# State-space tables: more product ticks inside the long doublings of each table group

**Trace summary.** The page is one execution under the profiler, slowest core; times in us unless marked ns, Lnnn a source line. Parts: engine busy times, 40 slices in busy tenths (PEclk is TensorE's granted clock), DMA queues, the critical chain, the costliest instruction groups (busy, mean ns, idle before and its releaser), DMA issues. The chain is left out here.

```text
span 2691.3 us, 30988 instructions
## 1 busy us (share of the span) xinstructions
PE 2407.5 (89%) x12028; PEld 1998.5 (74%) x12028; DVE 1639.2 (61%) x2371; ACT 1082.1 (40%) x1481; POOL 109.9 (4%) x181
## 2 busy tenths in 40 slices
PE   6997878999997788999999889888999889889996
PEld 5886657777776678777777768776778778777875
DVE  4445675556884355558999774645945554547754
ACT  4443444444332654453333642223543222234443
POOL 0000001001000001000000100001010000010100
PEclk9999989999998899999999999999999899989998
DMA  5566325657676235856565632239683322257753
GB/s 196 199 216 229 127 93 191 245 200 225 223 257 253 96 115 200 303 185 230 181 211 163 225 125 94 93 108 342 205 303 120 101 90 91 79 197 265 253 183 110
DMA packets 228099, 492.71 MB, mean 183 GB/s; under 512 B 16272, under 2 KB 57729, under 8 KB 222577
## 3 DMA queue, kind: packets, MB, share of 16 engines
q1 hardware_dynamic: 205872, 378.73, 42.2%
q0 software_dynamic: 22080, 112.00, 11.2%
HBM read 428.22 MB, written 62.46 MB: 182 GB/s over the span
## 5 line engine op out<-in xcount | busy, mean ns | idle before, releaser
L156 DVE TENSOR_TENSOR mm_lo<-mm_raw,mm_hi 128x1024 fp32r<-128x1024 f32 (+4 forms) x672 | 792.3, 1186 | 574.1 <-ACT mm_hi L149 567.0
L149 ACT CAST mm_hi<-mm_raw 128x1024 fp32r<-128x1024 f32 (+4 forms) x672 | 682.2, 1018 | 937.2 <-PE mm_acc L239 856.1
L239 PE MATMUL mm_acc<-mm_hi,mm_aT_hi 128*128 128x512 f32 (+5 forms) x2208 | 895.3, 405 | 109.8 <-DVE mm_lo L156 68.6
L239 PE MATMUL mm_acc<-mm_lo,mm_aT_hi 128*128 128x512 f32 (+5 forms) x2208 | 864.6, 392 | 0.0
L239 PE MATMUL mm_acc<-mm_hi,mm_aT_lo 128*128 128x512 f32 (+5 forms) x2208 | 863.5, 391 | 0.0
L239 PEld LDWEIGHTS mm_acc<-mm_hi,mm_aT_hi 128*128 128x128 f32 x2208 | 431.4, 195 | 212.8 <-DVE mm_lo L156 80.5
L239 PEld LDWEIGHTS mm_acc<-mm_hi,mm_aT_lo 128*128 128x128 f32 x2208 | 429.2, 194 | 79.6
L239 PEld LDWEIGHTS mm_acc<-mm_lo,mm_aT_hi 128*128 128x128 f32 x2208 | 430.7, 195 | 69.2 <-issue 1.0
L201 ACT ACTIVATE mm_stage<-mm_acc,mm_row_scale 128x512 f32<-128x512 f32 (+5 forms) x126 | 77.4, 667 | 102.3 <-PE mm_acc L239 66.1
L239 PE MATMUL mm_acc<-mm_hi,in_yT_hi 128*128 128x512 f32 x256 | 103.0, 402 | 5.3 <-DVE mm_lo L156 5.3
L239 PE MATMUL mm_acc<-mm_lo,in_yT_hi 128*128 128x512 f32 x256 | 101.8, 398 | 0.0
(11 more groups left out here) (592 smaller groups left out, 2493.4 us busy)
## 6 DMA issues: line engine op xcount, KB each, us to landing
mm_raw<-in_w_in SPq DMA_DIRECT2D x384, 512.0 KB, 5.3
mm_raw<-in_w_out SPq DMA_DIRECT2D x96, 512.0 KB, 5.3
mm_raw<-in_w_in SPq DMA_DIRECT2D x72, 464.0 KB, 5.0
mm_raw<-in_w_branch SPq DMA_DIRECT2D x48, 512.0 KB, 5.6
proj<-mm_stage SPq DMA_DIRECT2D x46, 512.0 KB, 3.1
mm_raw<-in_w_in SPq DMA_DIRECT2D x32, 416.0 KB, 4.8
home_tab<-s5t_tab POOLq DMA_DIRECT2D x4, 2048.0 KB, 8.5
s_tab<-home_tab POOLq DMA_DIRECT2D x8, 1024.0 KB, 5.8
```

The lines of the kernel that those rows point to most:

```text
L149: self.nc.scalar.copy(self.hi[:, c % RING, :, 0:t.w], self.raw[:, c % RAW, :, 0:t.w]).then_inc(self.hi_done, 1)
L156: self.nc.vector.tensor_tensor(self.lo[:, c % RING, :, 0:t.w], self.raw[:, c % RAW, :, 0:t.w], self.hi[:, c % RING, :, 0:t.w].bitcast(F32) ...
L239: last = nc.tensor.matmul(self.acc[s][m][:, 0:t.w], t.aT[a][:, k, m * P:(m + 1) * P], b[:, c % RING, k - k0, 0:t.w], start=(k == 0 and fir ...
```

**Starting point.**

| what | number |
|---|---|
| median of three runs | 2683.47 us |
| profiled execution: own time, span | 2693.06 us, 2691.3 us |
| PE, VectorE, ACT busy, share of the span | 89%, 61%, 40% |
| first matmul of the table stage, of the next stage | 604.02 us, 840.57 us |
| group part of the stage (first memset of a table) begins | 677.44 us |
| one tick of PE, by the spacing of the `mm_hi` casts where nothing waits | 2.72 us (512 columns), 2.26 us (416 columns) |
| the same spacing across a long doubling of groups 1 to 4 | 6.64, 5.46, 6.67, 6.67 us |
| store of one group of tables, issue to landing | 8.5 us median |
| granted clock, 810 to 823 us, 823 to 832, 832 to 845 | 1.00, 0.81, 0.65 |

**Computes.**

```python
dt = jnp.exp(log_dt)[:, None]
mag = jnp.exp(a_re * dt)
ab_re, ab_im = mag * jnp.cos(a_im * dt), mag * jnp.sin(a_im * dt)
...
_, _, s_re, s_im = lax.associative_scan(combine, (a_re_t, a_im_t, bu_re, bu_im), axis=1)
y = jnp.einsum('gcp,blgp->blgc', c_re, s_re) - jnp.einsum('gcp,blgp->blgc', c_im, s_im)
```

**Patch.** The preparation and the groups share 68 ticks over 31 points in place of 72 over 23. The point after the doubling from 16 is gone; the doubling from 32 has one point, that from 64 two, that from 128 three, each between or after its three instructions. The signal `table` is given right behind the last instruction of a group, ahead of the last point. Four ticks are run after the last point of the last group.

```diff
     levels = [1, 2, 4, 8, 16, 32, 64, 128]
+    points = {32: 1, 64: 2, 128: 3}
...
-        pace = Pace(mm, n_all, 7 + 4 * 4)
+        n_end = 4
+        in_group = 4 * sum(points.values())
+        pace = Pace(mm, n_all - n_end, 7 + in_group)
...
-                pace.pe(pe, 17)
+                pace.pe(pe, 1 + in_group)
+                mm.pe(pe, n_end)
...
-                pace.act(act, 17)
+                pace.act(act, 1 + in_group)
+                mm.act(act, n_end)
...
                     for i, n in enumerate(levels):
                         old, A, B = T[:, :, :, 0:n], ta[:, :, :, 0:n], tb[:, :, :, 0:n]
+                        due = points.get(n, 0)
                         L(TT(A, old, pc[:, i, h].unsqueeze(2).unsqueeze(3).broadcast_to([P, GROUP, 2, n]), ALU.mult))
+                        if due > 2:
+                            pace.dve(dve)
                         L(TT(B, T[:, :, ::-1, 0:n], ps_[:, i, h, :].unsqueeze(3).broadcast_to([P, GROUP, 2, n]), ALU.mult))
+                        if due > 1:
+                            pace.dve(dve)
                         L(TT(T[:, :, :, n:2 * n], A, B, ALU.add))
-                        if n >= 16:
+                        if i + 1 == len(levels):
+                            dve.sem_inc(s["table"], 1)
+                        if due:
                             pace.dve(dve)
-                    dve.sem_inc(s["table"], 1)
+                mm.dve(dve, n_end)
```

**After the run.** The edit hardly moved the run time (-0.26%).

| | before | after |
|---|---|---|
| median | 2687.52 us (20 runs) | 2681.31 us (20 runs) |
| ratio | | 0.9974, 95% interval 0.9964 to 0.9984: 4 to 10 us |
| profiled execution: time, span | 2693.06, 2691.3 us | 2678.66, 2676.8 us |
| table stage, first matmul to the next stage's first | 604.02 to 840.57: 236.6 us | 601.86 to 826.07: 224.2 us |
| a second profile of the same kernel, same stretch | 233.0 us | 228.2 us |

The kernel after the change is faster, by 7 us of 2687.5. The first profiles of the two kernels differ by 14.5 us. Of that, 2.2 us lie ahead of the stage, where nothing was changed, and the stage's 12.4 us shrink to 4.9 us in the second pair, so one pair of profiles doesn't give the size. The means of the stage differ by 8.6 us, close to the 7 us of the ratio.

What follows compares the result with a forecast made beforehand. PE's product stream was taken to bound the stage, VectorE mattering only where it withholds mm_lo, the table store only at the end. 9.5 + 1 - 4 = 6.5 us saved gave 2677 us, range 2667 to 2686.

Steps and rivals of the forecast that it cites:

- The store is covered, 7.2 us go.: Table stage's end: over 13 us of PE work cover the 9 us store; 8.35 us idling falls to about 1.1.
- The slow first ticks cost 2.3 us more.: After the idle at the stage's end: first ticks run at a reduced granted clock, estimated 2.3 us more gained.
- The groups gain only about 1 us, since the hole comes back at the opening.: Groups: doubling from 128 loses its 6.97 us hold, but a 6.8 us opening hole returns four times; about 1 us gained.
- The preparation and the first opening lose 4 us.: Preparation: two ticks a point, not three, start long VectorE chains with one chunk less ready; 4 us lost, first opening included.
- The sum.: Whole change: end 9.5 us plus groups 1 us less preparation 4 us, 6.5 us saved, 2677 us.
- The other side: VectorE never rebuilds its lead; openings cost one more tick each, preparation two: about 16 us against 9.5, 2690 us.

Runs made afterwards that it cites:

- the end alone: Kernel before with only the early table signal and four ticks kept for after the last point, old points in the groups; 2681.91 us, ratio 0.9979.

**Why the prediction was right, and where its terms were not.**

The main cause of the gain, 7 us or 0.26% (interval 0.16 to 0.36%), is that the last 2 MB store of tables now runs under matmuls. Before, VectorE's signal stood behind its last product ticks. The last table was done at 824.9 us, the store was issued at 831.46 us, and PE idled 8.35 us before the next stage. After, PE idles 2.49 us. With the early signal and the four kept ticks alone, the idle time was 1.1 us and the kernel took 0.9979 of the time before (0.9964 to 0.9994). With the new points and their shorter preparation alone, PE idled 8.35 us again and the kernel took 0.9995 (0.9984 to 1.0007). The two intervals overlap; it is the idle time, long in the four profiles with the late signal (8.1 to 8.4 us) and short in the four with the early one (1.1 to 3.1 us), that tells the causes apart. The early signal and the kept ticks were not tried apart from each other.

In what follows, a tick is one chunk of weights of the product stream. VectorE makes `mm_lo` of it, which PE needs. A point is a place in VectorE's table code where it turns to the stream for some ticks. The preparation is the part of the stage ahead of the four groups of tables, and the opening of a group is its doublings from 1 to 32 columns.

Point by point:

- **"The store is covered, 7.2 us go."** The mechanism is right, the size in the full change is 5.9 us (5.3 us in a second pair of profiles); with the end alone it was 7.2 us. The stream's 512 KB loads issued between 800 and 824 us took a median of 10.7 us after, where they took 4.5 us before (11.3 and 4.5 us in the second pair), and the late chunk held VectorE in the stage beyond PE's last matmul. While the store ran, its queue had the DMA engines nearly to itself. The rows of the loads, before and then after, and the rows of the two queues from 815 to 820 us after (packets, MB, share of the 16 engines; q0 carries the store, q1 the loads):

```profile
mm_raw<-in_w_in SPq DMA_DIRECT2D x4, 512.0 KB, 4.5
```

```profile
mm_raw<-in_w_in SPq DMA_DIRECT2D x5, 512.0 KB, 10.7
```

```profile
q0 software_dynamic: 114, 1.85, 87.1%
q1 hardware_dynamic: 87, 0.17, 9.0%
```

The Trainium skill, "DMA: Bandwidth & Descriptors", section "Queues, rings and completion order", says that each DMA engine takes turns packet by packet between the queues that have work for it. The trace agrees: the two queues moved packets in like numbers, 114 and 87, but the store's are some 16 KB each and the loads' some 2 KB, so the loads got a small part of the bytes. With the end alone the loads beside the store were slow too (a median of 8.3 us), but none of them held VectorE: PE's work ran on for 14.3 us past the last table there, and for 12.7 us in the full change (12.8 us in the second profile). Whether one more kept tick would close this gap was not tried.
- **"The slow first ticks cost 2.3 us more."** This was mis-sized: 1.0 us (1.15 us in the second pair). The forecast had them at full clock once the store was covered; behind an idle time of 2.49 us they were not. The granted clock there was 0.50 of 2.4 GHz before (841 to 846 us), and 0.70, between the two levels of 1.2 and 2.4 GHz, after (827 to 832 us). From the first matmul of the next stage to its first transposition it took 36.1 us before and 35.1 us after, and 34.3 us with the end alone at a clock of 1.00. On the way PE stands still for late weights in all of them, 7.79 us before and 8.39 us after, so part of what is won ahead of that hole is waited away. In the timelines of ACT, which waits for the weights, and of PE, before and then after:

```profile
862.50 1.04 ACT L149 CAST mm_hi<-mm_raw 128x1024 fp32r<-128x1024 f32 x1 [12.45 <-DMA mm_raw<-in_w_in]
...
864.86 0.80 PE L239 MATMUL mm_acc<-mm_hi,mm_aT_hi 128*128 128x512 f32 x1 [7.79 <-DVE mm_lo L156]
```

```profile
847.58 1.04 ACT L149 CAST mm_hi<-mm_raw 128x1024 fp32r<-128x1024 f32 x1 [13.05 <-DMA mm_raw<-in_w_in]
...
849.93 0.80 PE L239 MATMUL mm_acc<-mm_hi,mm_aT_hi 128*128 128x512 f32 x1 [8.39 <-DVE mm_lo L156]
```

- **"The groups gain only about 1 us, since the hole comes back at the opening."** Right. PE's waits for `mm_lo` were 11.1 us in five holes before and 9.9 us in four after (11.2 and 9.7 us in the second pair). The prediction put all five down to the doubling from 128; one of them, 1.18 us, followed the doubling from 64 in the fourth group:

```profile
816.25 0.45 PE L239 MATMUL mm_acc<-mm_hi,mm_aT_hi 128*128 128x416 f32 x1 [1.18 <-DVE mm_lo L156]
```

The long doubling from 128 lost its hole; the opening of each group, which had lost its point, got one, because 6.8 us without `mm_lo` is about as bad as 6.97 us. With a point put back after the doubling from 16, the waits fell to 0.7 us and the kernel to 0.9932 of the time before (0.9912 to 0.9953). So what the new points were worth in the long doublings was paid back at the openings, to all but 1 us. The opening is expensive for the little that it computes: its first fifteen instructions, of 16 to 256 elements, take 4.6 us, and at 16 elements each still takes 0.19 us. The Trainium skill, "VectorE: DVE Perf Modes", section "The TRN2 errata — SBUF-src ops pay a fixed extra latency per instruction", gives (N+151)/0.96 ns for an fp32 `tensor_tensor` addition, an estimate of 0.17 us at 16 elements and 2.29 us at 2048. The trace agrees at the large size (2.28 to 2.29 us, multiplications included) and is a little above it at the small one.
- **"The preparation and the first opening lose 4 us."** By the profiles this step failed. From the stage's first matmul to the first table, the preparation took 73.4 and 73.0 us before, 55.4 and 58.6 us after. Six ticks less at 2.72 us are 16.3 us; the mean difference is 16.2 us. PE's waits in it, for `mm_lo` and for the operands of transposes, were not longer either in the mean: 8.4 and 7.9 us before, 6.7 and 8.3 us after. One preparation scatters by some us about this count: with the new points alone it was 61.3 us for 16 ticks, 1.7 us above it, and with the end alone 66.5 us for 20 ticks, 4.0 us below. The kernel with a point after every doubling from 16 on kept its lead in the groups with two ticks a point. The hole at the first opening (1.9 us) is real, but is already among the four above. One run speaks the other way and stays unexplained: with the preparation cut to 15 ticks and nothing else moved but the six ticks into the groups, the kernel was 2 to 9 us slower, while its profile shows the stage (235.1 us) no longer than before (236.6 and 233.0 us) and 3 to 4 us more in the rest of the program.
- **The sum.** Forecast were 9.5 + 1 - 4 = 6.5 us. Measured are 5.9 us of idle time and 1.2 us in the groups, nothing clear of the scatter in the preparation, and 1.0 us behind the stage, 8.1 us in all, beside a time that is 7 us lower. The stage itself is 8.6 us shorter in the mean of two profiles where its terms make 7.1 us; the other 1.5 us are not accounted for. The forecast of 2677 us took the saving off a median of three runs, 2683.47 us, where twenty runs give 2687.52 us; that alone puts it 4 us under the measured 2681.31 us. The saving was good by luck in part: an end put too high and a loss that did not show cancelled.
- **The other side**, a lead never rebuilt with two ticks a point, did not happen: PE found its next chunk inside the doublings from 64 and 128.

**What to carry to other kernels.**

Before an engine's work is split at its longest instruction, add up every run between two points: a point taken from a run of many short instructions opens the same hole there. A store that ends a stage should be signalled by its producer ahead of any work that the signal doesn't need, with enough work kept for the other engines to cover the store and the loads that it delays. One profile of each kernel put 12.4 us into the changed stage here, where the times differ by 7 us; look for the size in a second pair.

**What the runs showed of the hardware.**

The same hole in the same kernel can cost 1.3 us more or less, by the clock that follows it. In the fourth group of the kernel before, PE had waited 2.74 us (until 826.03) in one execution and 2.80 us (until 821.38) in the other. The granted clock in the three microseconds behind it was 0.50 of 2.4 GHz in the first, and 1.00 in the second. Here are the rows by stretch of the first profile and then of the second; the columns are the stretch, its length, busy time and number of instructions of PE, PEld, DVE, ACT and POOL, granted clock, DMA share and GB/s:

```profile
826.00:829.00 3.00, 2.97 (x9) 2.83 (x10) 2.05 (x2) 0.00 (x0) 0.00 (x0) 0.50 0.58 163
```

```profile
821.40:824.40 3.00, 3.00 (x16) 2.98 (x17) 1.99 (x2) 0.40 (x1) 0.00 (x0) 1.00 0.54 173
```

The spacing of ACT's casts across the hole was 6.67 us in the first and 5.33 us in the second. The times of one and the same kernel, which range over 2680.96 to 2694.24 us, vary by more than this change brings; how much of that is such clock steps was not measured.
